# Moving the first batch's value-page requests behind the barrier that ends the input projection

## What was changed

The wait for the projection's `z_mm` and the first eight page requests ahead of the barrier go away. Batch 0 is then treated as the others: its first eight pages are asked for after the barrier and after the store of the last tile, its last eight after the rolling-cache values.

```diff
         for e, (n, t) in enumerate(Z_TILES):
             if (n, t) == Z_TILES[-1]:
-                pool.wait_ge(z_mm, Z_MM[2, "p7_1"])
-                pages_in(pool, pages[0:8], 0, cv, Vd, vd_in)
                 for i in range(4):
                     pool.wait_ge(z_out[i], 16 * stores_before(20 + i))
                 fence()
...
-        pages_in(pool, pages[8:], 8, cv, Vd, vd_in)
         for b in range(NB):
             if b > 0:
                 pages = page_numbers(pool, b)
                 pool.wait_ge(pv_d, b)
-                pages_in(pool, pages[0:8], 0, cv, Vd, vd_in)
+            pages_in(pool, pages[0:8], 0, cv, Vd, vd_in)
             pool.wait_ge(sw_mm, b + 1)
             window_far(pool, b, wv, vw_in)
             window_near(pool, b, wv, vw_in)
-            if b > 0:
-                pages_in(pool, pages[8:], 8, cv, Vd, vd_in)
+            pages_in(pool, pages[8:], 8, cv, Vd, vd_in)
```

## The computation

```python
hp, hs = rmsnorm(xp, norm_mix[l]), rmsnorm(xs, norm_mix[l])
# layer 0: one input projection, then two kinds of attention side by side
q1, q2, k1, k2, va, qb, kb, vb = even_project(hs, w_in_attn[i], pos_s)
# differential attention: keys and values of the past lie in pages of 128 rows,
# 16 pages for each of the 8 sequences, found by page_table
kc = cache_k_diff[i][page_table]; vc = cache_v_diff[i][page_table]
s1, s2 = q1 @ k1_all, q2 @ k2_all
oa = (softmax(s1) - lam * softmax(s2)) @ v_all
# dilated window attention on a rolling cache of 2048 rows, three dilations
ob = merge_by_denominator([dilated_branch_sample(qb, kcat, vcat, w, d) for (w, d) in DIL_PATTERNS])
x += even_merge(oa, ob, ...) ; x += hier_moe(rmsnorm(x))     # then layer 1: conv, MoE
```

## The kernel as it stood

| | |
|---|---|
| median of 3 runs | 1948.61 us |
| profiled execution: its own time | 1950.49 us |
| profiled execution: span | 1948.5 us |
| mean granted TensorE clock | 0.932 of full speed |
| TensorE matmul busy | 1624.7 us (83%) |
| VectorE busy | 695.3 us (36%) |
| ScalarE busy | 331.3 us (17%) |
| GpSimd busy | 213.5 us (11%) |
| share of the chain that ended last: TensorE, DMA, VectorE | 51%, 34%, 8% |

### Its profile

How to read it: one execution, slowest core, us unless ns; L and a number is a source line. 1 busy time by engine, 2 the same in 40 slices (tenths; PEclk the granted TensorE clock), 3 DMA queues, 4 the chain that set the end, 5 groups by cost and what they waited for, 6 DMA issues and landing times.

```text
span 1948.5 us, 32623 instructions
## 1 busy us (share of the span) xinstructions
PE 1624.7 (83%) x12772; PEld 773.9 (40%) x12772; DVE 695.3 (36%) x1351; ACT 331.3 (17%) x769; POOL 213.5 (11%) x356
## 2 busy tenths in 40 slices
PE   7999788888898888878877879998968877877784
PEld 3444355555545322222222347764532222323231
DVE  4446478866514300000000159984260000000005
ACT  3100254444302000000000020013120000000001
POOL 1000222322200100000000030000021000000000
PEclk9999799978898899998999989999979989999998
DMA  9995489988853899999999999923269999999995
GB/s 347 346 357 194 178 322 358 362 323 333 349 221 136 332 428 426 409 429 427 428 427 428 415 289 322 324 99 162 80 255 426 428 416 418 427 428 427 428 426 206
DMA packets 83829, 659.20 MB, mean 338 GB/s; under 512 B 15307, under 2 KB 15436, under 8 KB 45418
## 3 DMA queue, kind: packets, MB, share of 16 engines
q1 hardware_dynamic: 58906, 569.86, 73.6%
q0 software_dynamic: 24800, 87.65, 12.0%
HBM read 643.18 MB, written 96.53 MB: 380 GB/s over the span
## 4 chain that ended last, share of the span: by engine, by line
PE 51%; DMA 34%; DVE 8%; issue 3%; ACT 2%; SPq 1%; POOLq 0%; DVEq 0%; POOL 0%; ACTq 0%
DMA ring<-in 30%; PE ps L2294 14%; PE ps L2249 7%; PE ps L2457 6%; PE ps L1874 6%; PE ps L1838 4%; PE ps L2063 2%; DMA ring<-y_rows 2%; PE ps L2478 2%; DVE ring L1283 2%; PE ps L2048 1%; PE ps L2314 1%; PE ps L2003 1%; DMA out<-x 1%; DVE ring L1276 1%
## 5 line engine op out<-in xcount | busy, mean ns | idle before, releaser
L2294 PE MATMUL ps<-ring,big 128*32 128x512 f32 (+1 forms) x2688 | 468.6, 645 | 134.0 <-DMA ring<-in 128.1
L2294 PEld LDWEIGHTS ps<-ring,big 128*32 128x32 f32 (+1 forms) x2688 | 146.9, 130 | 451.2 <-issue 381.2
L1555 DVE TENSOR_TENSOR big<-big,ps 128x512 f32<-128x512 f32 x32 | 22.0, 687 | 822.5 <-PE ps L2294 777.4
L2314 PE MATMUL ps<-ring,big 128*32 128x512 f32 (+1 forms) x928 | 215.7, 606 | 20.2 <-ACT big L797 12.3
L797 ACT ACTIVATE big<-ps 128x512 f32<-128x512 f32 (+6 forms) x166 | 84.2, 516 | 819.4 <-PE ps L1838 517.4
L2249 PE MATMUL ps<-ring,big 128*128 128x512 f32 (+1 forms) x288 | 122.7, 608 | 5.7 <-ACT big L1191 4.8
L2457 PE MATMUL ps<-act_t,ring 128*128 128x288 f32 x512 | 124.4, 406 | 0.0
L2314 PE MATMUL ps<-act_t,big 128*32 128x512 f32 (+1 forms) x416 | 99.0, 594 | 15.5 <-ACT big L797 10.5
L2457 PEld LDWEIGHTS ps<-act_t,ring 128*128 128x128 f32 x512 | 97.2, 190 | 26.8
L1779 DVE SCALAR_TENSOR_TENSOR big<-big,par 128x512 f32<-128x512 f32 x240 | 103.8, 503 | 0.0
L1874 PE MATMUL ps<-ring,act_t 128*128 128x512 f32 x208 | 94.8, 604 | 6.1 <-DMA ring<-in 4.1
(11 more groups left out here) (322 smaller groups left out, 1771.2 us busy)
## 6 DMA issues: line engine op xcount, KB each, us to landing
ring<-in SPq DMA_DIRECT2D x180, 2048.0 KB, 18.5
out<-in SPq DMA_DIRECT2D x16, 4080.0 KB
ring<-in SPq DMA_DIRECT2D x128, 256.0 KB, 7.0
ring<-in POOLq DMA_DIRECT2D x128, 256.0 KB, 5.8
act_t<-in SPq DMA_DIRECT2D x16, 2048.0 KB
ring<-in SPq DMA_DIRECT2D x28, 1024.0 KB, 10.1
ring<-in SPq DMA_DIRECT2D x24, 512.0 KB, 6.2
ring<-in POOLq DMA_DIRECT2D x24, 512.0 KB, 4.9
```

The costliest lines, as they stand in the source:

```text
L2294: ins = mm(ps[half, i, :], XgT[:, par_, k, half], slot(eslots(w)[i], 8)[:, k, :], start=(k == 0), stop=(k == KC - 1))
L2314: ins = mm(ps[half, 5 + h, :], hbT[:, k, half], down_weights(w, odd)[:, k, h * 512:(h + 1) * 512], start=(k == 0), stop=(k == 3))
```

## Measured

Run time stayed within half a per cent, down by 0.49%.

| | before | with the change |
|---|---|---|
| median, 14 runs each | 1948.57 us | 1939.78 us |
| lowest to highest | 1941.77 to 1958.40 | 1933.32 to 1942.91 |
| profiled execution: its own time, span | 1950.49, 1948.5 us | 1937.89, 1935.9 us |
| mean granted TensorE clock | 0.932 | 0.937 |

The ratio to the kernel before is 0.9951, 95% interval 0.9937 to 0.9966: 9.5 us faster, between 6.6 and 12.3 (1948.57 us times one minus the ratio). The span fell by 12.6 us, but that is one execution of each kernel; runs of one kernel differ by more than that.

What follows compares the result with a forecast made beforehand. The prediction took the barrier between input projection and attention, held by GpSimd's drain, to bound the kernel where the change acts. It summed 1948.6 - 5.8 (barrier) - 0.7 (clock) = 1942.1 us, range 1938.5 to 1946.5.

Steps and rivals of the forecast that it cites:

- The barrier bounds, and its wait is all on the path: Between input projection and attention: every engine waits for GpSimd, 5.87 us through its drain; 5.8 us saved, all on the path.
- The drain waits for outstanding transfers: GpSimd's long drain at the barrier before attention was read as waiting for outstanding transfers, so it should shrink with them.
- the two stores that the prediction saw outstanding: At the barrier before attention, two stores remain outstanding with the change, one issued at 199 and one at 201 us.
- 5.8 us for the barrier: Before attention: VectorE's eviction end at 205.32 plus its drain opens the barrier near 206.4 instead of 212.2 us.
- 0.7 us for the clock: From the barrier into attention: a shorter idle of TensorE may give back about 0.7 us through the granted clock.
- The transfers behind the barrier do no harm: In attention: moved pages and rolling-cache values land by about 229 us, as before; those values are used at 238.6.
- The strongest way to slower: In attention: pages push rolling-cache values past their use and collide with next key pages, ending near 1955 us; slower: chance 0.05.

## Review

### Why the prediction was right, and the term that was too small

**The cause.** The kernel gained because GpSimd no longer holds the barrier ahead of attention: the barrier opened 6.4 us sooner (1.18 us instead of 7.62 us behind the last eviction), and TensorE, idle for 1.4 us instead of 7.8, then ran at half clock for about 7 us in one trace and 10 us in another instead of about 18 of the next 37, which gave 2.5 to 4.2 us more. The two make 9.0 to 10.7 us in two traces; timed, the kernel was 9.5 us faster in one set of runs and 7.0 us in another. When GpSimd signalled first, without a drain, and asked for the same pages at once, with nothing else moved, the gain was 8.4 us: so it is the barrier, not a better place for the pages.

**The barrier bounds, and its wait is all on the path: right.** The prediction took GpSimd's drain of 5.87 us as the last to end. With the pages still ahead but no drain, attention started 5.9 us sooner; the requests' own 4.6 us cost almost nothing.

**The drain waits for outstanding transfers: right.** In seven traces the drain at this barrier took from 3.46 to 7.17 us and always ended 1.5 to 1.8 us behind the last landing; at the next barrier of the kernel before, behind the same number of page requests, it took 10.59 us, and the last page landed 9.4 us after it was asked for. Moving the page requests to SyncE's queue freed the barrier only in part (4.6 us from the last eviction to attention, 5.8 us gained): GpSimd's stores then took about 6 us to land instead of 2.3, and it waited for them ahead of its drain and in it. Of the two stores that the prediction saw outstanding, one had landed when the drain began with the change; the other kept GpSimd's drain until 0.4 us ahead of VectorE's. The Trainium skill (PSUM — Partial Sum Buffer, Engine vs sequencer instructions) says that a drain waits for the engine to go fully idle; these runs agree, and show that for GpSimd this takes in the transfers it asked for. They are not all of it: at the end of the kernel before, GpSimd's drain took 4.39 us although its last traced transfer had landed 0.4 us before it began; why is open.

**5.8 us for the barrier: near, 6.4 measured.** VectorE's drain was put behind its last eviction in series, opening the barrier 1.1 us after that eviction's end. It starts ahead of the eviction's end (205.7 against 206.94 us), and attention started 0.5 us after it.

**0.7 us for the clock: the term that was mis-sized.** By the traces it is 2.5 to 4.2 us. TensorE ran the same 497 matmuls in 31.03 us at a granted clock of 0.75 before, and in 26.84 and 28.53 us at 0.90 and 0.85 with the change: more time at 2.4 GHz and less at 1.2. With 7 useless matmuls in the untouched barrier, and nothing else, they took 27.83 us and the kernel gained 3.5 us (0.2 to 6.8). The timings of the change are wider: 7.0 and 9.5 us less the barrier's 6.4 leave 0.6 and 3.1. The rows read ahead of the prediction (clock 0.64 in the barrier, 0.57 at 226 to 239 us) held the hint: in the second of these stretches TensorE was busy for 12.24 of 13.40 us, and the price could have been taken from groups that ran at both levels in the same trace: in the chain of waits, four scores (L1979) took 2.01 us at half clock and 1.08 us at full. The Trainium skill (TensorE: Matmul & The Clock Gate, Part 1) has the array throttled by default and activity releasing it, with which these runs agree.

**The transfers behind the barrier do no harm: right.** The rolling-cache values landed 10.8 us ahead of their use. The strongest way to slower, those values pushed past their use, did not come up even with all sixteen pages put ahead of them (7.6 us faster, like the change).

**What stays open.** With pages ahead and no drain, the trace shows 9.5 us less from the last eviction to the same instruction of VectorE, some 35 us into attention, but the timings only 2.9 us (-0.2 to 6.0). Half of its runs took as long as those with the change (1939.9 to 1942.7 us), the other half 1945.1 to 1952.4 us; where the slower ones lost the time is not known, as none of them was traced. The size of the clock's part is open too: it rests on one trace of the kernel before, and when SyncE asked for the pages, TensorE idled for 4.8 us and took 34.94 us for the next stretch, no more than 0.3 us longer than in one of the change's traces (33.03 and 34.72).

### What to carry to other kernels

In this kernel's barriers GpSimd's drain ended only behind the landing of all that GpSimd had asked for, so ask for prefetches behind the barrier, or signal without the drain where semaphores already cover the transfers; putting the prefetch on another queue helps only in part, since it slows the stores that GpSimd waits for. When a wait of some us on TensorE goes away, count the clock too: price the next stretch by the same instructions at either level in the trace.

### What the runs showed of the hardware

- At this barrier GpSimd's drain ended 1.5 to 1.8 us behind the last landing of its transfers in seven traces (210.1 to 211.9 us before, 205.1 to 206.6 with the change, 212.1 to 213.6 with SyncE asking for the pages). At the end of the kernel before, a drain took 4.39 us with its last traced transfer already landed.
- A 256 KB store landed in 2.3 us alone (with the change) and in 6.2 us beside eight page loads of another queue (with SyncE asking for the pages).
- An idle of 7.8 us on TensorE, in one trace, cost 2.5 to 4.7 us in the 35 us that followed, by the granted clock (0.75 against 0.85 and 0.90): a third to three fifths of the idle itself. An idle of 4.8 us cost nothing that stands out there (34.94 us against 33.03 and 34.72 behind an idle of 1.4).
- A float32 matmul of 128x512 leaves two records of 0.435 us at full clock, 0.87 us in all.
